# Attention outputs turned by DMA in a hybrid encoder block on eight cores, with a fourth score bank

## What was changed

`ao` gets four buffers instead of two. For each tile of queries SyncE issues one DMA transpose, SBUF to SBUF, from `ao` (128x512, bf16, 128 KB) into the columns of `attnT`; the transposes on TensorE and the copies on VectorE are gone. `attnT` shares memory with the keys of the second kv head, so SyncE also waits until the scores that read these columns are done; at most two transposes are under way, and VectorE waits for the one of four tiles before. In SyncE's program the two transposes of a block stand ahead of the block's table store. Bank 5 becomes a fourth bank for the scores.

```diff
--- before.py
+++ after.py
@@ -172,7 +172,7 @@
         attnT = view(R1, [4, L])
         KZ = [KT, view(R1, [L])]
         Pt = [[view(R4 + (b * 3 + d) * 1024, [512]) for d in range(3)] for b in range(2)]
-        ao = [view(R4 + 6144 + i * 1024, [512]) for i in range(2)]
+        ao = [view(R4 + 6144 + i * 1024, [512]) for i in range(2)] + [view(XS_OFF + 16384 + i * 1024, [512]) for i in range(2)]
 
         Esk = view(R2 + 64000, [2, 264])
         ones_b = view(R2 + 65056, [128])
@@ -263,7 +263,7 @@
 
         kz_set, k1_in, k0_set = sem("kz_set"), sem("k1_in"), sem("k0_set")
         score_done, P_done, pv_done = sem("score_done"), sem("P_done"), sem("pv_done")
-        rc_done, attn_done, aotr_done, attnT_done = sem("rc_done"), sem("attn_done"), sem("aotr_done"), sem("attnT_done")
+        rc_done, attn_done, aoT_in = sem("rc_done"), sem("attn_done"), [sem("aoT_in%d" % k) for k in range(2)]
 
         bc_in, ca_in, pre_done = sem("bc_in"), sem("ca_in"), sem("pre_done")
         tab_act, tab_dve, tab_ready, tab_step = sem("tab_act"), sem("tab_dve"), sem("tab_ready"), sem("tab_step")
@@ -359,6 +359,9 @@
         for _it, (_n, _k) in enumerate(its):
             for _d in taps(_n):
                 score_no[_it, _d] = len(score_no)
+
+        def score_bank(q):
+            return bank((0, 1, 2, 5)[q % 4])
 
         def scores_through(it):
             return score_no[it, taps(its[it][0])[-1]] + 1
@@ -466,9 +469,11 @@
                 n, kvh = its[it]
                 for d in taps(n):
                     q = score_no[it, d]
-                    pS = bank(q % 3)
-                    if q >= 3:
-                        PE.wait_ge(P_done, q - 2)
+                    pS = score_bank(q)
+                    if q == 3:
+                        PE.wait_ge(X_act, 8)
+                    elif q >= 4:
+                        PE.wait_ge(P_done, q - 3)
                     ins = PE.matmul(pS, lhsT=KZ[kvh][:, (n + d) * 128:(n + d + 1) * 128], rhs=QT[:, n, :],
                                     start=True, stop=d == 0)
                     if d != 0:
@@ -493,16 +498,6 @@
                         ins = PE.matmul(pO[:, j * 66:j * 66 + 65], lhsT=Pt[it % 2][d + 1][:, j * 128:(j + 1) * 128],
                                         rhs=Vx[:, n + d, kvh, 0:65], start=False, stop=j == 3 and ii == len(dl) - 1)
                 ins.then_inc(pv_done, 1)
-
-            def ao_tr(n):
-                PE.wait_ge(attn_done, 2 * n + 2)
-                if n >= 1:
-                    PE.wait_ge(attnT_done, n)
-                for k in range(4):
-                    ins = PE.transpose(bankb(5)[:, k * 128:(k + 1) * 128], ao[n % 2][:, k * 128:(k + 1) * 128], ident_b)
-                ins.then_inc(aotr_done, 1)
-
-
 
             def wt(b, e):
                 n = 6 * b + e
@@ -562,15 +557,12 @@
                     wt(b - 1, 5)
                 if o >= 2:
                     wt(b, 2 * o - 3)
-                if it >= 2 and it % 2 == 0:
-                    ao_tr(it // 2 - 1)
             PE.wait_ge(P_done, len(score_no))
             pe_gate(0)
             wt(15, 4)
             wt(15, 5)
             pe_gate(1)
             kw(15, 65)
-            ao_tr(NT - 1)
             pe_gate(2)
 
         def pe_gate(q):
@@ -644,7 +636,6 @@
             gate = pe_gate
             for q in range(3, gates_before(0)):
                 gate(q)
-            PE.wait_ge(attnT_done, 32)
             PE.wait_ge(kev_done, 16)
             PE.wait_ge(wev_done, 96)
             PE.wait_ge(gz_done, 4)
@@ -724,6 +715,8 @@
             PE.wait_ge(wglu_in, 16)
             PE.wait_ge(sg_done, 128)
             pe_glu(0)
+            for k in range(2):
+                PE.wait_ge(aoT_in[k], 16 * 16)
             PE.wait_ge(wab_in, 16)
             PE.wait_ge(wsb_in, 16)
             pe_branch(0)
@@ -862,7 +855,7 @@
                     A.wait_ge(score_done, q + 1)
                     if it >= 2:
                         A.wait_ge(pv_done, it - 1)
-                    A.activation(out=Pt[it % 2][d + 1], in_=bank(q % 3), func=AF.Exp, scale=0.125).then_inc(P_done, 1)
+                    A.activation(out=Pt[it % 2][d + 1], in_=score_bank(q), func=AF.Exp, scale=0.125).then_inc(P_done, 1)
 
             def w_evac(b, e):
                 n = 6 * b + e
@@ -1239,9 +1232,9 @@
                 n, kvh = its[it]
                 pO = bank(3 + it % 2)[:, 0:264].rearrange("p (j c) -> p j c", j=4)
                 DV.wait_ge(rc_done, it + 1)
-                if n >= 2 and kvh == 0:
-                    DV.wait_ge(aotr_done, n - 1)
-                tt(ao[n % 2][:, kvh * 256:(kvh + 1) * 256].rearrange("p (j d) -> p j d", j=4), pO[:, :, 0:64],
+                if n >= 4 and kvh == 0:
+                    DV.wait_ge(aoT_in[n % 2], 16 * ((n - 4) // 2 + 1))
+                tt(ao[n % 4][:, kvh * 256:(kvh + 1) * 256].rearrange("p (j d) -> p j d", j=4), pO[:, :, 0:64],
                    rc[it % 2].unsqueeze(2).to_broadcast([128, 4, 64]), ALU.mult).then_inc(attn_done, 1)
 
             def product(b):
@@ -1278,11 +1271,6 @@
                                                   in1=pK[0:16, 392 + gi * 16:408 + gi * 16], op0=ALU.mult, op1=ALU.add)
                 ins.then_inc(kev_done, 1)
 
-            def attnT_evac(n):
-                DV.wait_ge(aotr_done, n + 1)
-                DV.tensor_copy(out=attnT[:, :, n * 128:(n + 1) * 128],
-                               in_=bankb(5)[:, 0:512].rearrange("p (k c) -> p k c", k=4)).then_inc(attnT_done, 1)
-
             DV.wait_ge(u_done, 32)
             DV.wait_ge(utr_done, 16)
             DV.wait_ge(qktr_done, NT)
@@ -1293,8 +1281,6 @@
             for p in range(2):
                 total(0, p)
             for it in range(len(its)):
-                if it >= 3 and it % 2 == 1:
-                    attnT_evac((it - 3) // 2)
                 if it + 2 < len(its) and it % 4 == 1:
                     product((it + 2) // 4)
                 recip(it)
@@ -1304,7 +1290,6 @@
                 if it >= 4 and it % 4 == 1:
                     k_evac(it // 4 - 1, it)
             k_evac(15, 65)
-            attnT_evac(NT - 1)
 
         def dve_scan():
             def frac(g):
@@ -1507,7 +1492,7 @@
             store_k(PL, 14, kp14_out)
             PL.wait_ge(tab_out[0], 128)
             PL.wait_ge(tab_out[1], 128)
-            PL.wait_ge(aotr_done, NT)
+            PL.wait_ge(attn_done, 64)
             for pp in range(2):
                 for d in range(2):
                     PL.memset(Gcs[pp][d], 0.0).then_inc(gz_done, 1)
@@ -1662,7 +1647,17 @@
             def load_h(n):
                 SP.dma_start(out=hTg[n], in_=hT_d[0][:, :, n * 512:(n + 1) * 512]).then_inc(hg_in[n], 16)
 
+            def turn_ao(n):
+                SP.wait_ge(attn_done, 2 * n + 2)
+                SP.wait_ge(score_done, scores_through(min(2 * n + 3, 63)))
+                if n >= 2:
+                    SP.wait_ge(aoT_in[n % 2], 16 * (n // 2))
+                SP.dma_start_transpose(out=attnT[:, :, n * 128:(n + 1) * 128], in_=ao[n % 4]).then_inc(aoT_in[n % 2], 16)
+
+            SP.wait_ge(hT_out[1], 32)
             for b in range(16):
+                turn_ao(2 * b)
+                turn_ao(2 * b + 1)
                 store_tab(b)
                 if b < 14:
                     store_k(SP, b, kp_out[b % 2])
@@ -1678,8 +1673,8 @@
                     load_tab(0)
             store_k(SP, 15, kp_out[1])
             SP.wait_ge(attn_done, 64)
-            SP.wait_ge(aotr_done, NT)
             for k in range(2):
+                SP.wait_ge(aoT_in[k], 16 * 16)
                 SP.wait_ge(tab_out[k], 128)
             for g in range(1, 4):
                 load_tab(g)
```

## The computation

```python
def reference(x, ...):                       # one layer
    h = rmsnorm(x, norm1_g)
    q, k, v, u, g_attn, g_ssm = jnp.split(h @ w_in, SPLITS, axis=-1)
    q, k = partial_rope(q), partial_rope(k)
    attn = windowed_gqa(q, k, v, attn_sink)  # |i-j| <= 128, 8 heads, 2 kv heads, head_dim 64
    ssm = bidirectional_s5(u, ...)           # 32 groups x 16 channels, state 64
    merged = (jax.nn.sigmoid(g_attn) * (attn @ w_attn_branch)
              + jax.nn.sigmoid(g_ssm) * (ssm @ w_ssm_branch))
    x = x + merged @ w_out
    h2 = rmsnorm(x, norm2_g)
    x = x + (jax.nn.silu(h2 @ w_ffn_gate) * (h2 @ w_ffn_up)) @ w_ffn_down
    return rmsnorm(x, norm_f_g)
```

## The kernel as it stood

| | before |
|---|---|
| median of 3 runs | 1915.89 us (1914.94 to 1917.04) |
| the profiled execution | span 1915.9 us on the slowest core |
| all cores | 1908.0 to 1915.9 us |
| PE busy | 1813.5 us (95%) |
| DVE busy | 911.5 us (48%) |
| ACT busy | 679.5 us (35%) |
| POOL busy | 451.5 us (24%) |

### One profiled run, no edit

One profiled execution on the slowest core, in us unless ns is written; L12 is line 12 of the kernel. 1 busy time (PEld: TensorE's weight loads), 2 busy tenths in 40 slices (PEclk: granted clock), 3 DMA queues, 4 the chain that ended last, 5 costly groups with the idle time before them and its releaser, 6 DMA issues.

```text
span 1915.9 us, 30863 instructions; the slowest of 8 cores (1908.0 to 1915.9 us)
## 1 busy us (share of the span) xinstructions
PE 1813.5 (95%) x10344; PEld 914.9 (48%) x10344; DVE 911.5 (48%) x1443; ACT 679.5 (35%) x1178; POOL 451.5 (24%) x465
## 2 busy tenths in 40 slices
PE   5989799789899899999999999999999999999998
PEld 3656455445555554444444444444444444444443
DVE  4887588638788734655643232322323223232222
ACT  3644498758788751001012121221212112121111
POOL 2000588635454432434330000000000000000000
PEclk9999899899999999999999999999999999999999
DMA  9533423674554467999888120212102021120201
GB/s 234 178 104 99 96 99 115 157 170 146 162 154 136 135 167 216 269 237 284 239 165 163 45 88 23 77 34 76 56 34 88 12 84 49 44 81 16 80 1 55
DMA packets 99083, 223.76 MB, mean 117 GB/s; under 512 B 22392, under 2 KB 57780, under 8 KB 92212
## 3 DMA queue, kind: packets, MB, share of 16 engines
q1 hardware_dynamic: 61012, 153.07, 24.7%
q0 software_dynamic: 24768, 28.88, 10.8%
q10 hardware_dynamic: 13152, 39.85, 5.8%
HBM read 174.07 MB, written 76.01 MB: 131 GB/s over the span
## 4 chain that ended last, share of the span: by engine, by line
PE 82%; issue 4%; DVE 4%; ACT 3%; DMA 3%; POOL 1%; SPq 1%; DVEq 0%; ACTq 0%; POOLq 0%
PE psum L763 16%; PE psum L782 16%; PE psum L768 16%; PE psum L592 9%; PE psum L717 6%; PE psum L703 6%; PE psum L432 2%; PE psum L472 2%; PE psum L689 2%; PE psum L609 1%; DMA arena<-kps 1%; PE psum L475 1%; PE psum L404 1%; SPq L350 1%; DMA tabs<-arena 1%
## 5 line engine op out<-in xcount | busy, mean ns | idle before, releaser
L763 PE MATMUL psum<-arena 128*128 128x512 bf16 x1408 | 332.6, 379 | 1.4 <-DVE arena L1404 1.3
L768 PE MATMUL psum<-arena 128*128 128x512 bf16 x1408 | 332.6, 379 | 0.0
L1440 DVE TENSOR_TENSOR arena<-psum,arena 128x512 bf16<-128x512 f32 x176 | 121.7, 691 | 425.0 <-PE psum L768 416.7
L782 PE MATMUL psum<-arena 128*128 128x512 bf16 x1408 | 305.2, 379 | 0.0
L998 ACT ACTIVATE arena<-psum 128x512 f32<-128x512 f32 x176 | 105.0, 597 | 448.0 <-PE psum L763 446.3
L592 PE MATMUL psum<-arena 128*128 128x512 bf16 x1024 | 234.8, 382 | 18.7 <-ACT arena L921 17.4
L768 PEld LDWEIGHTS psum<-arena 128*128 128x128 bf16 x1408 | 137.8, 98 | 166.1
L782 PEld LDWEIGHTS psum<-arena 128*128 128x128 bf16 x1408 | 137.7, 98 | 166.2
L1557 POOL TENSOR_SCALAR arena<-arena 128x1 f32<-128x1 f32 x64 | 12.1, 190 | 864.4 <-ACT arena L1006 537.4
L763 PEld LDWEIGHTS psum<-arena 128*128 128x128 bf16 x1408 | 136.5, 98 | 161.3 <-issue 2.3
L592 PEld LDWEIGHTS psum<-arena 128*128 128x128 bf16 x1024 | 98.8, 98 | 132.9 <-issue 27.6
(11 more groups left out here) (145 smaller groups left out, 2307.1 us busy)
## 6 DMA issues: line engine op xcount, KB each, us to landing
arena<-x SPq DMA_DIRECT2D x64, 512.0 KB, 6.6
arena<-x2s SPq DMA_DIRECT2D x64, 512.0 KB, 4.3
tabs<-arena SPq DMA_DIRECT2D x16, 1024.0 KB, 4.2
arena<-tabs SPq DMA_DIRECT2D x32, 512.0 KB
sgs<-arena ACTq DMA_DIRECT2D x16, 1024.0 KB, 5.7
arena<-sgs SPq DMA_DIRECT2D x16, 1024.0 KB, 11.3
x2s<-arena ACTq DMA_DIRECT2D x32, 512.0 KB, 8.5
y<-arena SPq DMA_DIRECT2D x32, 512.0 KB, 2.6
```

Of the source, the lines that this page charges most:

```text
L763: ins = PE.matmul(bank(mo % 2), lhsT=wfg[mo // 4][:, k, ms], rhs=hh[:, k, :], start=k == 0, stop=k == 7)
L768: ins = PE.matmul(bank(2 + mo % 2), lhsT=wfu[mo // 4][:, k, ms], rhs=hh[:, k, :], start=k == 0, stop=k == 7)
L782: ins = PE.matmul(bank(4 + half), lhsT=aT[:, mo, sub * 128:(sub + 1) * 128], rhs=wfd[mo // 4][:, mo % 4, half * 512:(half + 1) * 512], sta ...
L1440: DV.tensor_tensor(out=aT[:, mo, :], in0=bank(2 + mo % 2), in1=sgf[mo % 2], op=ALU.mult).then_inc(aT_done, 1)
```

## Forecast, written ahead of the run

It took PE as the attention loop's pace, ACT next at 8.9 us a block; with SyncE at 9.3 us the block falls from 9.93 to about 9.5 us, 0.43 x 16 = 7 us gained: 1909 us, 8 in 10 between 1901 and 1940.

## Timing with the edit

New time over old: 1.009, so slower.

The change makes the kernel slower: 1935.43 us median (1915.89 before), ratio 1.009 with a 95% interval of 1.0074 to 1.0106, about 17 us. One of its five executions took 2196.57 us with both dies at a lower clock; the ratio leaves it out, and the other four have a median of 1932.7 us. The profiled execution has a span of 1934.4 us, and its cores spread from 1908.1 to 1934.4 us, where before they lay between 1908.0 and 1915.9 us.

What follows compares the result with a forecast made beforehand.

Steps and rivals of the forecast that it cites:

- PE sets the pace: Attention loop: PE issues in order and idles 14.9 us before output transposes; 27.6 us of its chain leaves the engines.
- a block of 9.5 us: Attention loop: four iterations fall from 9.93 to about 9.5 us, 7 us gained over 16 blocks.
- GpSimd's 8.6 us: Attention loop: POOL's busy time a block, with its waits for DVE close behind ACT's limit of 8.9 us.
- SyncE's block: SyncE's queue in the attention loop: near 6.9 of 9.93 us used before, 9.3 us with two transposes.
- The price of a transpose: SyncE's queue: 1.2 us of issuing for each DMA transpose, an estimate above neighbouring single issues of 0.3 to 0.7 us.
- 6.9 + 2.4 = 9.3 us: SyncE's issuing a block: near 6.9 us of existing stores and gaps plus 2.4 us for two transposes.
- The other side: Attention loop: transposes hold the queue 2.5 us each, SyncE needs 11.9 us a block, late table stores, 1947 us; slower 0.33.
- later stages unchanged: After the attention loop: later stages follow unchanged, because PE paces them.

## Review

### Why the prediction was wrong

**The main cause.** SyncE's queue became the pace of the attention loop. With two DMA transposes in each block of four iterations it needs 10.5 us of issuing (eight short-kernel stores 6.4, one more 0.55, transposes 2.57, table store 0.46, the rest gaps), and the loop it must keep up with repeats every 9.93 us. Table stores then go out late, VectorE waits for the buffers they hold, and a block takes 10.68 us. With the transposes kept and four of the eight stores left out the block was 9.93 us again and the ratio to the kernel before 1.0004 (0.9976 to 1.0033); with six small issues a block, 2.7 to 3.9 us together, added to the kernel before, and no transposes by DMA at all, it was 1.005 (1.0015 to 1.0085), with a block of 11.06 us.

**Step that failed: "PE sets the pace" of the loop.** The prediction read TensorE's idle time before its output transposes, 14.9 us, as a cost of the transposes and counted on a block of 9.5 us. The pace was a ring in which GpSimd makes the products of the state-space tables and VectorE adds them up, each waiting for the other: 4.5 us of VectorE, 5.0 us of GpSimd and 0.4 us between them, 9.92 us together. With the transposes taken away from every engine the block stayed at 9.92 us and the kernel at 0.9977 (0.9945 to 1.0009) of before; with three of GpSimd's products a block cut to half and TensorE untouched the block fell to 9.18 us and the kernel to 0.9944 (0.9915 to 0.9973). Even VectorE's copy of 0.41 us, a member of the ring, gave nothing back: without it VectorE's product beside GpSimd's took 1.49 instead of 1.16 us and ended at the same distance, 1.60 us, from the start of GpSimd's. The profile before had the ring: GpSimd's timeline repeats to 0.01 us, and the transposes waited for VectorE, so the question was what VectorE waited for. Four engines at 85 to 91% busy say that the limit is close to all of them, not which one holds it. The prediction named GpSimd's 8.6 us and "its waits" as close behind ScalarE, and did not ask what those waits were for.

**Step that was sized too low: SyncE's block.** The price of a transpose came out, 1.2 us estimated and 1.20 us measured in the median (26 of the 32 on the slowest core took 1.17 to 1.29 us); it was a guess from the neighbouring issues. The sum did not: 6.9 + 2.4 = 9.3 us against 10.5. It took the short-kernel stores at 5.69 us, though they also stood there once with 6.54 us; in a full queue they take 6.4 us, with transposes or without (6.35 to 6.43 us with the six small issues instead), because one of the eight takes 1.38 instead of 0.73 us. Why that one is not known. The two transposes, 2.57 instead of 2.4 us, the table store, 0.46 instead of 0.33 us, and the gaps, 0.5 instead of 0.3 us, did the rest. With 9.3 us SyncE would have fitted into the 9.93 us of the ring; with 10.5 us it does not.

**The other side was named, with a wrong threshold.** The prediction let the time go up only if a transpose held the queue for 2.5 us (1947 us). Half of that was enough, because the free time was 3.2 us of a block that does not get shorter, and the stores grew into it. The way was the one named there, late table stores. The measured 1935 us lies inside the stated 1901 to 1940 us, but that is no credit to the forecast of a gain.

**Off the loop.** The prediction had later stages unchanged. Merge and feed-forward are (1192.1 and 1192.6 us). But the four blocks with two 1 MB loads grew by 5.0 us, more than the ten blocks before them (3.3 us). Here transposes stand behind the loads in the queue (start, us, of the kernel after):

```profile
341.92 1.29 SPq L1648 DMA_DIRECT2D arena<-hTs  x2
343.43 7.52 SPq L1655 DMA_TRANSPOSE arena<-arena  x2
351.10 0.46 SPq L1636 DMA_DIRECT2D tabs<-arena  x1
```

and on the slowest core VectorE waited once for the table store until it had landed, 16.7 us, where before the longest such wait was 9.1 us:

```profile
DVE arena L1223 <- DMA tabs<-arena: 18.7, 2, 16.7
```

With the transposes in the same place but half of the stores gone, the two took 7.16 us there as well, and the stretch was 47.0 us: a queue with free time makes this up, a full one carries it on. The full queue without transposes stayed at 49.5 us, so it takes both; that a late transpose is what adds the last 4 to 5 us is read from the timeline and was not isolated. The slowest core lost another 7.3 us between the loop and the first scan product, where SyncE sent its last stores late; that differs from core to core (0.8 us in the median), and no run separates it.

The Trainium skill, "DMA: Bandwidth & Descriptors", section "Rules for kernel authors", says of spreading DMAs over issuing engines that they share the same DMA engines, and that it only saves sequencer issue time. Issue time is what ran short here: with a DMA share of 0.46 the DMA engines were half idle, and the queue was what was full; no run here moves issues to another engine. The Trainium skill, "Advanced Engine Details and Errata", section "X-Bar Transpose (TRN2)", calls transposing DMAs as fast as regular ones. The trace does not agree, and the measurement decides. The issue held SyncE for 1.2 us against 0.46 us for the table store. And the packets of SyncE's DMA queue took 24.7% of a span of 1915.9 us for 153.07 MB before, 26.1% of 1934.4 us for 157.27 MB after: about 32 us for the 4.2 MB of the transposes against 473 us for the rest, some two and a half times as long per byte. A plain DMA in packets as small was not run.

### What to carry to other kernels

Idle time before an instruction is worth something only if the engine it waited for would not be the pace anyway. Follow the waits back from an instruction until they reach the same instruction one period earlier: where the way there is all work, only what lies on it can shorten the period. An engine's busy time and its waits add up to the period for every engine, so that sum points at none. A queue that issues DMAs is an engine with a budget per period like any other: before moving work there, add all its issues over one period, at the price they have in a full queue, and compare with the period itself, not with the one hoped for. A queue that is nearly full passes on delays that one with free time absorbs.

### What the runs showed of the hardware

- A DMA transpose of 128x512 bf16 from SBUF to SBUF held the issuing queue for 1.17 to 1.29 us in 26 of 32 cases and up to 5.44 us behind two loads of 1 MB. It landed at the earliest 2.4 us after its issue, 2.5 us in the median and at most 12.5 us. 32 of them added about 17,400 packets (116490 against 99083), 544 each.
- Eight stores of 3.5 to 4 KB in short runs mostly cost the queue 5.64 to 5.69 us with pauses between blocks and 6.35 to 6.43 us in a full queue; a table store of 1 MB costs 0.33 to 0.46 us. The bytes moved say nothing of the issue time.
- A VectorE product of 128x512 f32 that started 0.44 us after a GpSimd product of the same size took 1.16 us, one that started 0.11 us after it took 1.49 us; both ended 1.60 us after GpSimd's start.
